# A new opening order for a fused encoder trunk: later block-1 projections, eight early weight halves in the gather ring

## The diff under test

The opening (step 0 and the first 36 picks) is written in a new order, and nothing else of the computation changes.

- Step 0's own chunks keep their order, but scores, spatial mixing and softmax come in between them earlier. Of step 1's chunks, KV stands between the branch products and the output product, and Q between the output product and the transposes of the channel mixer's input; ZU and ZV move behind the first side scores of step 0.
- Queries 1, 2 and 3 of step 0 and their side scores are no longer in one stretch; they alternate with GA0, GA1, GB0 and GB1 of step 1 and with the first picks.
- Eight halves (ZU, ZV, GA0, GA1 of step 1) instead of four are loaded early, into slots 1 to 8 of the gather ring; gather n (n = 1 to 8) waits until its slot's half is used.
- ScalarE computes the root of the second norm of step 0 ahead of the eviction of step 1's Q. The merge multiplies the gMLP side first.
- VectorE does rope, the layer norm and the first four picks before the second quarter of the routing.

```diff
--- before.py
+++ after.py
@@ -84,7 +84,6 @@
...
 ROUTES = 4
-QRY_BANK = (4, 5, 2, 3)
 R_HEADS = PH // ROUTES
@@ -95,9 +94,9 @@
...
     query = [W_QRY0 + c for c in range(4)]
-    order = [(0, c) for c in dense] + [(1, Q), (1, KV), (0, W_GMLP), (0, W_ATTN), (1, ZU), (0, W_OUT0), (0, W_OUT1),
-                                       (1, ZV)] + [(0, c) for c in query]
-    order += [(1, c) for c in [GA0, GA1, GB0, GB1] + tail + query]
+    order = [(0, c) for c in dense + [W_GMLP, W_ATTN]] + [(1, KV), (0, W_OUT0), (0, W_OUT1), (1, Q), (0, W_QRY0)]
+    order += [(1, ZU), (1, ZV), (0, W_QRY0 + 1), (1, GA0), (1, GA1), (0, W_QRY0 + 2), (0, W_QRY0 + 3), (1, GB0), (1, GB1)]
+    order += [(1, c) for c in tail + query]
     order += [(2, c) for c in dense + tail + query]
@@ -111,9 +110,10 @@
...
-EARLY = [2 * NUMBER[1, c] + j for c in (GA0, GA1) for j in range(2)]
-EARLY_AFTER = {(0, KV): 0, (0, ZU): 1, (0, GB1): 2, (0, W_ATTN): 3}
-assert len(EARLY) == WSLOTS and EARLY[-1] == EARLY[0] + WSLOTS - 1
+EARLY = [2 * NUMBER[1, c] + j for c in (ZU, ZV, GA0, GA1) for j in range(2)]
+EARLY_AFTER = {(0, ZV): 0, (0, GA0): 1, (0, GA1): 2, (0, GB0): 3, (0, GB1): 4, (0, W_GMLP): 5, (0, W_ATTN): 6, (1, KV): 7}
+HALVES = [n for n in range(2 * len(ORDER)) if n not in EARLY]
+LOAD_NO = {n: m for m, n in enumerate(HALVES)}
@@ -210,12 +210,16 @@
...
-            return uv_ring[:, RING - 1 - i, :, :].rearrange("p r (k n) -> p (r k) n", n=BANK)
+            return uv_ring[:, 1 + i, :, :].rearrange("p r (k n) -> p (r k) n", n=BANK)
...
+
+        def query_bank(d, c):
+
+            return 4 + c % 2 if d == 0 or c < 2 else c
@@ -296,11 +300,12 @@
...
-                if n >= WSLOTS:
-                    sp.wait_ge(w_used, n - WSLOTS + 1)
+                m = LOAD_NO[n]
+                if m >= WSLOTS:
+                    sp.wait_ge(w_used, HALVES[m - WSLOTS] + 1)
                 width = cols_of(c) * (KT if c >= W_QRY0 else KT // 2)
-                sp.dma_start(w_ring[:, n % WSLOTS, 0:width], w_halves[l, 2 * c + j, :, 0:width])\
-                    .then_inc(w_landed[n % WSLOTS], 16)
+                sp.dma_start(w_ring[:, m % WSLOTS, 0:width], w_halves[l, 2 * c + j, :, 0:width])\
+                    .then_inc(w_landed[m % WSLOTS], 16)
@@ -371,8 +376,8 @@
...
                     pool.wait_ge(ids_ready, n // TOPK + 1 if n < R_PICKS else n // R_PICKS + R_HEADS)
-                if n == RING - WSLOTS:
-                    pool.wait_ge(w_used, EARLY[-1] + 1)
+                if 1 <= n < RING:
+                    pool.wait_ge(w_used, EARLY[n - 1] + 1)
                 if n >= RING:
@@ -391,10 +396,12 @@
...
                 if n in EARLY:
-                    pe.wait_ge(early_landed[n - EARLY[0]], 16)
-                    return early_buf(n - EARLY[0])
-                pe.wait_ge(w_landed[n % WSLOTS], 16 * (n // WSLOTS + (1 if n < EARLY[0] else 0)))
-                return w_ring[:, n % WSLOTS, :].rearrange("p (k n) -> p k n", n=cols)
+                    i = EARLY.index(n)
+                    pe.wait_ge(early_landed[i], 16)
+                    return early_buf(i)
+                m = LOAD_NO[n]
+                pe.wait_ge(w_landed[m % WSLOTS], 16 * (m // WSLOTS + 1))
+                return w_ring[:, m % WSLOTS, :].rearrange("p (k n) -> p k n", n=cols)
@@ -490,15 +497,19 @@
...
-            def gmlp_branch(d):
+            def spat_transposes(d):
                 pe.wait_ge(spat_ready, d + 1)
...
+
+            def gmlp_branch(d):
                 pe.wait_ge(branchT_ready, 2 * d + 1)
...
-            def attn_branch(d):
+            def attn_transposes(d):
                 pe.wait_ge(attn_ready, d + 1)
...
+
+            def attn_branch(d):
                 pe.wait_ge(branchT_ready, 2 * d + 2)
@@ -520,14 +531,14 @@
...
-                if d == 0 and c == 2:
-                    pe.wait_ge(in_out[1], ZV + 1)
+                if d == 0 and c >= 2:
+                    pe.wait_ge(qry_ready, c - 1)
                 for j in range(2):
...
                         for k in range(KT):
-                            last = pe.matmul(bank(QRY_BANK[c])[:, n * P:(n + 1) * P], w[:, k, s * P:(s + 1) * P],
+                            last = pe.matmul(bank(query_bank(d, c))[:, n * P:(n + 1) * P], w[:, k, s * P:(s + 1) * P],
                                              xT[d % BLOCKS][:, k, :], start=(k == 0), stop=(k == KT - 1))
@@ -562,39 +573,46 @@
...
             xm_transposes(1)
-            project_in(0, (ZU, ZV))
+            project_in(0, (ZU,))
             qk_transposes(0)
+            project_in(0, (ZV,))
+            scores(0)
             project_in(0, (GA0, GA1))
-            scores(0)
-            project_in(0, (GB0, GB1))
             spatial(0)
             probs_transposes(0)
-            project_in(1, (Q,))
+            project_in(0, (GB0,))
             probs_values(0)
-            project_in(1, (KV,))
+            spat_transposes(0)
+            project_in(0, (GB1,))
+            attn_transposes(0)
             gmlp_branch(0)
             attn_branch(0)
-            project_in(1, (ZU,))
+            project_in(1, (KV,))
             project_out(0)
-            project_in(1, (ZV,))
+            project_in(1, (Q,))
             xf_transposes(0)
...
             sides(0, 0)
+            project_in(1, (ZU, ZV))
             query(0, 1)
+            sides(0, 1)
+            v_picks(0, 0, 8)
+            project_in(1, (GA0,))
+            v_picks(0, 8, 11)
+            project_in(1, (GA1,))
+            v_picks(0, 11, 15)
             query(0, 2)
-            sides(0, 1)
+            sides(0, 2)
+            v_picks(0, 15, 20)
             query(0, 3)
-            sides(0, 2)
             sides(0, 3)
-            pe.wait_ge(qry_ready, ROUTES)
-            project_in(1, (GA0, GA1))
-            v_picks(0, 0, 8)
+            v_picks(0, 20, 26)
             project_in(1, (GB0,))
-            v_picks(0, 8, 12)
+            v_picks(0, 26, 30)
             project_in(1, (GB1,))
-            v_picks(0, 12, 24)
+            v_picks(0, 30, 33)
             qk_transposes(1)
-            v_picks(0, 24, 35)
+            v_picks(0, 33, 35)
             for e in range(STEPS - 1):
@@ -625,8 +643,10 @@
...
                 probs_values(d)
+                spat_transposes(d)
                 gmlp_branch(d)
                 v_picks(e, 45, 49)
+                attn_transposes(d)
                 attn_branch(d)
@@ -745,7 +765,7 @@
...
                 used(d, W_QRY0 + c)
-                act.activation(turned[:, 4 * c:4 * c + 4, :], bank(QRY_BANK[c]).rearrange("p (s n) -> p s n", s=4),
+                act.activation(turned[:, 4 * c:4 * c + 4, :], bank(query_bank(d, c)).rearrange("p (s n) -> p s n", s=4),
                                ACT.Copy).then_inc(qry_ready, 1)
@@ -794,47 +814,51 @@
...
             take_z(0, ZU)
+            take_qkT(0)
             take_z(0, ZV)
             root()
-            take_qkT(0)
+            exps(0)
             take_gates(0, (GA0, GA1))
-            exps(0)
-            take_gates(0, (GB0, GB1))
             take_probsT(0)
+            take_gates(0, (GB0,))
+            take_spatT(0)
+            take_gates(0, (GB1,))
+            take_attnT(0)
+            take_kv(1)
+            take_mergedT(0)
+            root()
             take_q(1)
-            take_kv(1)
-            take_spatT(0)
-            take_attnT(0)
-            take_z(1, ZU)
-            take_mergedT(0)
-            take_z(1, ZV)
-            root()
             take_xfT(0)
...
             take_sides(0, 0)
+            take_z(1, ZU)
+            take_z(1, ZV)
+            gate_exps(0, 0)
             take_query(0, 1)
+            take_sides(0, 1)
+            gelus(0, 0, 2)
+            root()
+            gelus(0, 2, 8)
+            take_gates(1, (GA0,))
+            gelus(0, 8, 10)
+            gate_exps(0, 1)
+            gelus(0, 10, 12)
+            take_gates(1, (GA1,))
+            gelus(0, 12, 14)
             take_query(0, 2)
-            take_sides(0, 1)
-            gate_exps(0, 0)
+            take_sides(0, 2)
+            gelus(0, 14, 20)
             take_query(0, 3)
-            take_sides(0, 2)
             take_sides(0, 3)
-            take_gates(1, (GA0, GA1))
-            gelus(0, 0, 4)
-            gate_exps(0, 1)
-            gelus(0, 4, 8)
+            gelus(0, 20, 22)
+            gate_exps(0, 2)
+            gelus(0, 22, 26)
             take_gates(1, (GB0,))
-            gelus(0, 8, 12)
+            gelus(0, 26, 30)
             take_gates(1, (GB1,))
-            gelus(0, 12, 16)
-            gate_exps(0, 2)
-            gelus(0, 16, 20)
-            root()
-            gelus(0, 20, 24)
+            gelus(0, 30, 32)
+            gate_exps(0, 3)
             take_qkT(1)
-            gelus(0, 24, 28)
-            gate_exps(0, 3)
-            gelus(0, 28, 32)
             for e in range(STEPS - 1):
@@ -1025,10 +1049,12 @@
...
             def merge(d):
-                vec.wait_ge(w_used, halves_used(d, W_ATTN))
```

(25 more changed lines are left out.)

## The computation

```python
xn = rms_norm(h, norm_mix_g[l])
q, k, v, z_gmlp, g_a, g_b = jnp.split(xn @ w_in[l], SPLIT_POINTS, axis=-1)      # 1024 -> 3840
attn = sliding_window_attention(rope(q), rope(k), v, attn_sinks[l])            # 8 heads of 64
u, v = jnp.split(gelu(z_gmlp), 2, axis=-1); spat = u * (w_spatial @ layer_norm(v) + b)
merged = sigmoid(g_a) * (attn @ w_attn_branch[l]) + sigmoid(g_b) * (spat @ w_gmlp_branch[l])
h = h + merged @ w_out[l]
# PEER: 8 heads, two sides of 128 keys each, 16 experts per head = 128 experts per token
x = rms_norm(h, norm_ffn_g[l]);  q = x @ w_query[l]
s1, s2 = q1 @ sub_keys[:, 0], q2 @ sub_keys[:, 1]        # top 16 of each, then top 16 of the 256 sums
h = h + sum_k softmax(score)_k * gelu(x . u_tab[e_k]) * v_tab[e_k]
```

## Baseline

| | us |
|---|---|
| median of 3 runs (lowest, highest) | 1730.19 (1730.07, 1730.94) |
| the profiled execution's own time, its span | 1728.62, 1726.8 |
| TensorE busy | 1310.9 (76%) |
| VectorE busy | 1152.1 (67%) |
| ScalarE busy | 494.1 (29%) |
| GpSimd busy | 602.6 (35%) |
| mean granted TensorE clock | 0.888 of full speed |
| moved by DMA | 676.03 MB, mean 391 GB/s |

### Its profile

How to read it: one execution, slowest core, us unless ns; L and a number is a source line. 1 busy time by engine, 2 the same in 40 slices (tenths; PEclk the granted TensorE clock), 3 DMA queues, 4 the chain that set the end, 5 groups by cost and what they waited for, 6 DMA issues and landing times.

```text
span 1726.8 us, 13014 instructions
## 1 busy us (share of the span) xinstructions
PE 1310.9 (76%) x3828; PEld 652.9 (38%) x3828; DVE 1152.1 (67%) x2442; ACT 494.1 (29%) x1435; POOL 602.6 (35%) x523
## 2 busy tenths in 40 slices
PE   7998866879767499796967588987886655767664
PEld 3548322437422243343722143443752222222221
DVE  2215699644787867745589786764498789766566
ACT  2301443321233223412233232442232322223222
POOL 0001233332444422322344523233244543554542
PEclk9999888998888799898988789899898878888987
DMA  9886998998999999999999999999899999999996
GB/s 347 284 321 248 362 420 341 384 420 351 417 420 420 420 392 419 420 421 368 414 419 420 420 384 419 420 407 421 356 404 420 420 420 399 382 419 421 420 420 281
DMA packets 96566, 676.03 MB, mean 391 GB/s; under 512 B 12528, under 2 KB 12528, under 8 KB 15344
## 3 DMA queue, kind: packets, MB, share of 16 engines
q0 software_dynamic: 73728, 536.90, 75.6%
q1 hardware_dynamic: 22768, 138.30, 20.7%
HBM read 674.12 MB, written 1.05 MB: 391 GB/s over the span
## 4 chain that ended last, share of the span: by engine, by line
PE 35%; DMA 32%; DVE 20%; issue 6%; ACT 3%; POOL 3%; SPq 0%; POOLq 0%; DVEq 0%
DMA uv_ring<-in_peer_uv,ids 32%; PE ps L404 13%; PE ps L555 10%; DVE uv_ring L1158 7%; PE ps L530 6%; DVE h L1170 4%; PE ps L490 3%; POOL uv_ring L382 3%; PE ps L410 1%; ACT L769 1%; DVE pair_i L1058 1%; DVE pair_i L1061 1%; PE ps L540 1%; DVE pair_s L1060 1%; DVE pair_s L1057 1%
## 5 line engine op out<-in xcount | busy, mean ns | idle before, releaser
L555 PE MATMUL ps<-uv_ring,diag 128*128 128x512 f32 x1488 | 791.9, 684 | 317.6 <-ACT diag L783 277.2
L382 POOL DMA_INDIRECT uv_ring<-in_peer_uv,ids x512 | 601.1, 1174 | 1097.3 <-PE ps L555 702.8
L1158 DVE SCALAR_TENSOR_TENSOR uv_ring<-xf,uv_ring 128x1024 f32<-128x1024 f32 x512 | 623.0, 1225 | 387.5 <-DMA uv_ring<-in_peer_uv,ids 379.5
L555 PEld LDWEIGHTS ps<-uv_ring,diag 128*128 128x128 f32 x1488 | 309.8, 217 | 769.4 <-ACT diag L783 386.8
L769 ACT ACTIVATE acts<-dots 128x2 f32<-128x2 f32 x256 | 52.0, 203 | 856.1 <-DVE uv_ring L1158 855.8
L404 PE MATMUL ps<-w_ring,xT 128*128 128x512 f32 (+1 forms) x608 | 261.9, 587 | 15.5 <-ACT xT L668 10.7
L1170 DVE SCALAR_TENSOR_TENSOR h<-uv_ring,coef,h 128x1024 f32<-128x1024 f32 x140 | 179.3, 1281 | 41.7 <-ACT coef L773 41.4
L404 PEld LDWEIGHTS ps<-w_ring,xT 128*128 128x128 f32 x608 | 118.1, 196 | 152.7 <-issue 132.9
L783 ACT ACTIVATE diag<-ident,coef 128x128 f32<-128x128 f32 x372 | 137.7, 397 | 89.2 <-PE ps L555 81.6
L530 PE MATMUL ps<-xT,w_ring 128*128 128x128 f32 x1024 | 125.7, 287 | 4.5 <-ACT xT L743 4.5
L530 PEld LDWEIGHTS ps<-xT,w_ring 128*128 128x128 f32 x1024 | 124.2, 203 | 7.5 <-ACT xT L743 6.1
(11 more groups left out here) (134 smaller groups left out, 647.5 us busy)
## 6 DMA issues: line engine op xcount, KB each, us to landing
w_ring<-in_w_halves SPq DMA_DIRECT2D x116, 1024.0 KB, 8.7
uv_ring<-in_peer_uv,ids POOLq DMA_INDIRECT x512, 13.8
w_ring<-in_w_halves SPq DMA_DIRECT2D x8, 512.0 KB, 11.1
uv_ring<-in_w_halves SPq DMA_DIRECT2D x4, 1024.0 KB, 8.4
keysT<-in_keys_t SPq DMA_DIRECT2D x2, 1024.0 KB, 11.4
h<-in_x SPq DMA_DIRECT2D x2, 512.0 KB, 7.5
gain_mix<-in_norm_mix_g SPq DMA_DIRECT2D x2, 512.0 KB, 9.6
gain_ffn<-in_norm_ffn_g SPq DMA_DIRECT2D x2, 512.0 KB, 20.2
```

The costliest lines, as they stand in the source:

```text
L382: pool.indirect_dma_start(out=uv_ring[:, n % RING, :, :].rearrange("p t d -> p (t d)"), out_offset=None, in_=peer_uv, in_offset=bass.Indir ...
L555: mm = pe.matmul(acc[:, j * BANK:(j + 1) * BANK], diag[:, i % DIAGS, :], uv_ring[:, n % RING, 1, j * BANK:(j + 1) * BANK], start=(c == 1), ...
L1158: vec.scalar_tensor_tensor(out=row, in0=xf[n // PICKS % BLOCKS][:, :], scalar=1.0, in1=row, op0=ALU.mult, op1=ALU.mult, accum_out=dots[:, ...
```

## Expected

TensorE was taken to bound the kernel to the first side scores, VectorE to the 36th pick, then gathers. A 16 us lead, cut to 9 by ring rounds and by 2 to 4 more, left about 7: 1723 us, range 1716 to 1730.

## Measured

About level: a run takes 0.44% less time than it did.

| | before | after |
|---|---|---|
| median of 10 runs each, us | 1729.89 | 1720.67 |
| lowest to highest, us | 1726.66 to 1730.94 | 1718.95 to 1726.68 |
| profiled execution, its span, us | 1728.62, 1726.8 | 1719.52, 1717.7 |
| mean granted TensorE clock | 0.888 | 0.886 |

The ratio is 0.9956, with a 95% interval of 0.9946 to 0.9966: 0.44% faster, about 8 us by the ratio and 9.2 us by the medians. Busy time of all engines and the bytes moved are the same within 0.6%, so the time came out of waits.

The account below looks back on a forecast made before the run.

Parts of the forecast that it names:

- two rounds through the ring: Gathers 5 to 8 wait for GA0 and GA1 behind picks 2 and 5; VectorE waits about 10 and 7 us.
- the lead of 9: Lead left at about 201 us, with rope, layer norm and four more picks behind VectorE's waits: 9 us.
- 13.8 us for ZU and ZV of step 1: Path to the first side score: removing ZU (6.87 us) and a third of ZV's 20.88 us saves 13.8 us.
- The root and the small waits: Before the first side score: root no longer behind the eviction, step 0's small waits filled, about 5 us together.
- About 3 us of starved TensorE: Beside step 0's gates and branches: seven early halves need over 400 GB/s, costing about 3 us.
- The first side score at about 135 us: End of TensorE's opening path: first side score moves from 151.04 to about 135, a 16 us lead.
- Query 2 and the late gather 9: Query 2 behind picks 9 and 13 delays the routing's third quarter; gather 9 comes near its use: minus 2 to 4 us.
- The lead at the 36th pick reaches the end whole: After the 36th pick: gather-bound work keeps its order, so the remaining lead, about 7 us, is kept whole.
- The way to the other side: Ring rounds take 14 us each instead of about 10, query 2 delays routing 6 us more: lead gone, 1733 us.

## Afterwards

### Why the prediction was right, and which of its terms were off

Predicted were 1723 us with a range of 1716 to 1730; measured were 1720.67 us for the 1729.89 us of before, a ratio of 0.9956. The direction was right, and so was the outline: a lead on TensorE's path to the first side score, most of it lost in two rounds through the ring, the rest kept to the end. That the time came out so close is in part luck. The lead at the first side score was 24.0 us where 16 were forecast, and what was given back up to the softmax of step 1 was 14.3 us where 9 were forecast; the two errors cancel for the most part. The sum was also loose in itself: 17 us of waits in place of 11.97 take 5 us from a lead of 16 and not 7, and the lead of 9 less "2 to 4" is 5 to 7, of which the forecast took the upper end.

**Main cause of the measured gain.** It is the norm's square root on ScalarE, moved ahead of one eviction. Before, the root of the second norm stood in ScalarE's list behind the gelu of a projection chunk that it has nothing to do with; VectorE waited 6.33 us for the root, and TensorE, once through with that chunk, stood idle for 4.36 us. That one line moved in the kernel before gave 1723.40 us (ratio 0.9959, interval 0.9945 to 0.9973, for 0.9956 of the whole change; by the medians 6.6 us of 9.2). The whole change without it gave 1728.62 us (0.9991, interval 0.9980 to 1.0001). The rest of the new order wins about as much as it loses, and both sides are large: the changed kernel with the chunks ZU and ZV put back ahead of the first side score took 1735.35 us, 14.7 us more, and with GA0 and GA1 projected ahead of the first v picks it took 1703.71 us, 17 us less. The other parts of the change (the order of the merge, the earlier scores and softmax of step 0, the two more chunks loaded early) were not timed by themselves. The forecast had the root in one term with small waits and did not say that it would be what is left.

- *13.8 us for ZU and ZV of step 1 off the path to the first side score.* Right in size: with only these two chunks put back the side score came 14.7 us later. The 14.7 us that this kernel took more than the change are not only their matmuls, since TensorE then stood idle for 10.32 us behind the side score and ran at a granted clock of 0.60 after it.
- *The root and the small waits, about 5 us together.* Mis-sized. The wait of TensorE was 4.36 us, and it had a second price: the granted clock of the next 13 us was 0.74 of full speed, a mixture of the two levels of 1.2 and 2.4 GHz, after full speed until the engine fell idle. The transposes took 1.98 us instead of 0.89 and the query 9.01 instead of 7.43: 2.7 us more. Two waits of 0.69 us for evictions went as well. Together about 8.4 us. The Trainium skill, page "TensorE: Matmul & The Clock Gate", section "What's actually happening", has the clock at half rate after idleness; the rows on the transposes and the query agree with it.
- *About 3 us of starved TensorE, since seven early halves need over 400 GB/s.* Wrong. In the changed kernel TensorE waited for no weight between 12 and 150 us. Step 0 kept its four ring slots of prefetched weights; between 58 and 82 us the DMA engines moved 392 GB/s, before 267, and TensorE was busy for all of the 24 us.
- *The first side score at about 135 us.* It came at 127.06, 24.0 us earlier: 13.7 for the chunks, 4.4 for the wait, 2.7 for the clock, 1.4 for the two small waits, 1.3 in the first projections (28.40 for 27.14), where no instruction was changed, and 0.5 that I assign to nothing.
- *Two rounds through the ring: waits of about 10 us for pick 5 and 7 us for pick 7, in place of 11.97 us for a coefficient.* A round is this: gathers 5 and 6 wait for slots lent to GA0, GA0 stands on TensorE behind a v pick, and that pick waits for VectorE and ScalarE; gathers 7 and 8 do the same with GA1. Right: 9.80 and 6.33 us, with 0.57 for pick 6. Gathers 5 to 8 went at 168, 172, 182 and 185 us instead of the 175, 178, 189 and 193 I gave, because the whole sequence stood earlier. With GA0 and GA1 projected ahead of the first v picks all waits of VectorE for gathers up to the softmax were 4.9 us for 23.3, and the kernel took 1703.71 us.
- *Query 2 and the late gather 9 cost 2 to 4 us.* Too small. The wait for query 2's side score was 1.21 us, but gathers from pick 8 on cost another 6.6 us (23.3 less 16.7), and the first coefficient and the root of the layer norm 1.7 us. All waits of VectorE between the side score and the softmax of step 1 are 26.2 us for 12.0: 14.2 given back where I had 9.
- *The lead at the 36th pick reaches the end whole.* Right: the lead at the softmax of step 1, which follows that pick, was 9.7 us (7 predicted), and the medians are 9.2 us apart. From that mark to the end of the span the six profiled kernels took 1433 to 1437 us, with the mark at anything from 267.73 to 305.48 us.
- *The way to the other side, longer rounds and a late query 2.* It did not come, though its length of a round did: pick 7 followed pick 5 by 13.7 us (173.78 to 187.51). The forecast's own gather times, 175 and 189, were 14 us apart as well. The lead was not used up because it was 8 us larger than forecast, and query 2 held VectorE up for only 1.21 us where 6 were named.

A gather that finds the queues empty landed 5.51 us after its issue (issued at 168.17). The Trainium skill, page "DMA: Bandwidth & Descriptors", section "Anatomy of one DMA — SWDGE (gpsimd) path", has a fit of 2.0 us plus bytes over 436 KB per us; that is an estimate of 4.4 us for 1 MB, and the trace, 1.1 us above it, decides.

### What to carry to other kernels

Before moving large blocks, look in each in-order engine's list for a tiny instruction that stands behind an eviction it doesn't need: here one `Sqrt` behind one `Gelu` held back TensorE for 4.4 us and cost it 2.7 us of clock on top, and moving it alone brought about as much (0.41%) as the whole rewritten opening (0.44%). When a buffer is lent to early data, have its last user ahead of everything that depends on what the buffer is to hold next. Otherwise the loan becomes a round through all engines, with the DMA queues empty (0.00 busy for 10 us here); projecting the two lent chunks ahead of the first v picks was worth 17 us more.

### What was not expected of the hardware

- The clock's price after a short idle time: 4.36 us of idleness on TensorE were followed by transposes and a query at 1.98 + 9.01 us for 0.89 + 7.43 us. With the root put back in the changed kernel the wait was 4.42 us and the query took 9.97 us.
- A switch of ScalarE's function showed as 1.28 us of table load and nothing more: the gelu started at 132.13 and took 0.60 us, the load stands at 132.75, the root at 134.04. Among the first picks of the changed kernel the load is on the way where its function is already awaited: the load at 152.10, ahead of the first gelu, and the one at 154.57, ahead of the root of the layer norm, stand in the chain that ended last. The load behind that root (156.08) does not, since the next gelu waits for VectorE until 159.58, and the second round (173.78 to 187.51) has none.
- Once the queues were full, one gather (issued at 197.12) took 20.55 us to land, nearly four times the 5.51 us on empty queues, while the DMA engines moved 407 GB/s from 200 to 250 us. The eight gathers behind gather 8 had all started within 12 us. That the late gathers 5 to 8 made the queue behind them and so cost VectorE a second time in this way fits the kernel with GA0 and GA1 ahead, where the waits for all gathers were 4.9 us for 23.3, but it was not tried by itself.
